# Four tokens of a page to a partition, with the mask's columns in the same order

## What was changed

A new function `quad_of` takes the place of `pages_of` for keys and values (the indexer's keys stay with `pages_of`). Page k of a group of four lands in partitions 32k to 32k + 31, four successive tokens to a partition; the transfers are issued in the order 0, 2, 1, 3. Partition p of a group then holds tokens 4p to 4p + 3. The columns of the mask row are written in that order.

```diff
+        def quad_of(eng, dst, cache, b, p0, s):
+            at0 = b * PAGES + p0
+            _, four = nc.values_load_multi_w_load_instructions(
+                ptab[0:1, at0:at0 + 4], [eng.engine], min_val=0, max_val=POOL - 1,
...
+            for k in (0, 2, 1, 3):
+                eng.dma_start(dst[32 * k:32 * k + 32], cache[0, bass.ds(four[k], 1)].rearrange(
+                    "a (p t) g d -> p (a t g d)", t=4)).then_inc(s, 16)
...
-                pages_of(sp, lambda k: k_slot(n)[:, k, :], cache_k, 2 * q + s, 4 * ch, 4, s_kp[n % 8])
+                quad_of(sp, k_slot(n).rearrange("p t d -> p (t d)"), cache_k, 2 * q + s, 4 * ch, s_kp[n % 8])
...
-                        pages_of(pool, lambda k: Vp[:, s, 4 * part + k, :], cache_v, 2 * q + s, 4 * part, 4, s_vp[2 * part + s])
+                        quad_of(pool, Vp[:, s, 4 * part:4 * part + 4, :].rearrange("p t d -> p (t d)"), cache_v, 2 * q + s, 4 * part,
+                                s_vp[2 * part + s])
...
-                link(TS(biasD[:, 0:PAST], scD[:, 0:PAST], TAKEN_LIM, BLOCKED, ALU.is_ge, ALU.mult))
+                link(TS(biasD[:, 0:PAST].rearrange("p (c t r) -> p c r t", t=4, r=128),
+                        scD[:, 0:PAST].rearrange("p (c r t) -> p c r t", t=4, r=128), TAKEN_LIM, BLOCKED, ALU.is_ge, ALU.mult))
```

More of the change, by code:

```diff
@@ L567, in pages_of @@
                     "a s g d -> s (a g d)" if len(cache.shape) == 5 else "a s d -> s (a d)")).then_inc(s, 16)
+        def quad_of(eng, dst, cache, b, p0, s):
+            at0 = b * PAGES + p0
+            _, four = nc.values_load_multi_w_load_instructions(
+                ptab[0:1, at0:at0 + 4], [eng.engine], min_val=0, max_val=POOL - 1,
+                skip_runtime_bounds_check_because="the table holds pages of the pool and the transfer checks its own bounds")
+            for k in (0, 2, 1, 3):
+                eng.dma_start(dst[32 * k:32 * k + 32], cache[0, bass.ds(four[k], 1)].rearrange(
+                    "a (p t) g d -> p (a t g d)", t=4)).then_inc(s, 16)
         def part_of(t):
```

## The computation

```python
sc = _index_scores(qi, wi, ki_all)
_, idx = lax.top_k(jnp.where(causal, sc, -jnp.inf), n_sel)
...
logits = jnp.einsum('btkgd,btjkd->btkgj', qg, k_sel, ...) * (HEAD_DIM ** -0.5)
p = jax.nn.softmax(jnp.where(valid, logits, -jnp.inf), axis=-1)
o = jnp.einsum('btkgj,btjkd->btkgd', p, v_sel)
```

## The kernel as it stood

| what | value |
|---|---|
| time, median of 3 runs | 2890.55 us (2887.62 to 2891.82) |
| profiled execution, own time | 2892.03 us |
| its span | 2890.3 us |
| TensorE busy | 2715.7 us, 94% of the span |
| VectorE busy | 1971.4 us, 68% |
| ScalarE busy | 1184.4 us, 41% |
| GpSimd busy | 1690.9 us, 59% |
| moved by DMA | 409.60 MB, mean 142 GB/s |
| value pages | 128 transfers of 128.0 KB, median 4.0 us to landing |
| key pages | 128 transfers of 128.0 KB, medians 2.2 to 3.1 us |

### Profiler output for the unedited kernel

One profiled execution on the slowest core, in us unless ns is written; L12 is line 12 of the kernel. 1 busy time (PEld: TensorE's weight loads), 2 busy tenths in 40 slices (PEclk: granted clock), 3 DMA queues, 4 the chain that ended last, 5 costly groups with the idle time before them and its releaser, 6 DMA issues.

```text
span 2890.3 us, 51984 instructions
## 1 busy us (share of the span) xinstructions
PE 2715.7 (94%) x19888; PEld 2471.6 (86%) x19888; DVE 1971.4 (68%) x2793; ACT 1184.4 (41%) x2223; POOL 1690.9 (59%) x1974
## 2 busy tenths in 40 slices
PE   5897999999989779998999999999999999999998
PEld 2595588889964549997999999999999988999998
DVE  2426699996867543226777777777777765677896
ACT  2313323332115432215555555555555555444432
POOL 0143354443330064446777777777777777888893
PEclk9899999999979989998999999999999999999999
DMA  9722255652258683442244333433334345534534
GB/s 347 266 74 74 70 181 169 184 169 74 72 180 297 204 267 107 123 136 74 73 126 122 120 117 111 132 112 118 120 116 132 112 145 149 146 102 137 146 121 144
DMA packets 534799, 409.60 MB, mean 142 GB/s; under 512 B 31928, under 2 KB 482132, under 8 KB 533972
## 3 DMA queue, kind: packets, MB, share of 16 engines
q1 hardware_dynamic: 508482, 363.25, 41.3%
q10 hardware_dynamic: 17387, 24.04, 2.7%
q0 software_dynamic: 8704, 19.27, 2.2%
HBM read 372.69 MB, written 34.50 MB: 141 GB/s over the span
## 4 chain that ended last, share of the span: by engine, by line
PE 75%; DVE 12%; POOL 5%; DMA 3%; issue 3%; ACT 2%; SPq 0%; ACTq 0%; DVEq 0%; POOLq 0%
PE ps L2218 32%; PE ps L1574 21%; PE ps L2167 8%; POOL wlo L1011 4%; PE ps L2180 2%; PE ps L1608 2%; DMA raw<-in_w_ada 2%; DVE yb L2497 1%; DVE ye L2500 1%; PE ps L1629 1%; DVE prod L2481 1%; DVE scP L2394 1%; PE ps L1816 1%; PE ps L2018 1%; PE ps L1772 1%
## 5 line engine op out<-in xcount | busy, mean ns | idle before, releaser
L1011 POOL TENSOR_TENSOR wlo<-raw,whi 128x256 fp32r<-128x256 f32 x992 | 960.1, 998 | 288.2 <-ACT whi L1394 287.4
L962 POOL TENSOR_TENSOR wlo<-raw,whi 128x256 fp32r<-128x256 f32 (+1 forms) x424 | 359.2, 877 | 467.2 <-ACT whi L1061 467.1
L1394 ACT ACTIVATE whi<-raw 128x512 fp32r<-128x512 f32 x620 | 387.4, 629 | 446.0 <-PE ps L2218 206.7
L1574 PE MATMUL ps<-XH,whi 128*128 128x288 f32 (+1 forms) x1760 | 391.6, 304 | 14.6 <-POOL wlo L962 8.7
L2218 PE MATMUL ps<-XH,whi 128*128 128x288 f32 x1344 | 397.6, 296 | 6.4 <-POOL wlo L1011 6.4
L2218 PE MATMUL ps<-XH,wlo 128*128 128x288 f32 x1344 | 397.6, 296 | 0.0
L2218 PE MATMUL ps<-XL,whi 128*128 128x288 f32 x1344 | 397.6, 296 | 0.0
L2218 PE MATMUL ps<-x1R,whi 128*128 128x288 f32 x1344 | 396.3, 295 | 0.0
L1574 PE MATMUL ps<-XL,whi 128*128 128x288 f32 (+1 forms) x1760 | 378.6, 296 | 0.0
L1574 PE MATMUL ps<-XH,wlo 128*128 128x288 f32 (+1 forms) x1760 | 378.0, 296 | 0.0
L2167 PE MATMUL ps<-fH,whi 128*128 128x288 f32 x1120 | 335.4, 299 | 25.5 <-POOL wlo L1011 17.5
(11 more groups left out here) (418 smaller groups left out, 5584.0 us busy)
## 6 DMA issues: line engine op xcount, KB each, us to landing
raw<-in_w_up SPq DMA_DIRECT2D x176, 512.0 KB, 4.1
raw<-in_w_ada SPq DMA_DIRECT2D x152, 512.0 KB, 4.8
raw<-in_w_down SPq DMA_DIRECT2D x160, 256.0 KB, 3.7
raw<-in_w_in SPq DMA_DIRECT2D x68, 512.0 KB, 5.8
Vp<-in_cache_v POOLq DMA_DIRECT2D x128, 128.0 KB, 4.0
raw<-in_w_out SPq DMA_DIRECT2D x32, 512.0 KB, 4.0
fR<-f_far ACTq DMA_DIRECT2D x28, 576.0 KB, 5.1
f_far<-four SPq DMA_DIRECT2D x40, 288.0 KB, 2.7
```

What stands on the lines that cost most here:

```text
L962: last = G.tensor_tensor(l[:, a:a + width // 4], raw_of(u, m)[:, a:a + width // 4], h[:, a:a + width // 4].bitcast(F32), ALU.subtract)
L1011: last = G.tensor_tensor(lp[:, a:a + 256], src[:, a:a + 256], hp[:, a:a + 256].bitcast(F32), ALU.subtract)
L1394: A.activation(w_half(whi, i, p, h), form_of(p)[:, h * 512:h * 512 + 512], ACT.Copy).then_inc(s_hi, 1)
L1574: ins = mm(dst[:, t, :], wt, x(k0 + k, t), start=st, stop=sp_)
```

## Measured

New time over old: 1.0057, so slower.

The changed kernel took 2905.67 us (median of 6 runs, 2902.72 to 2914.00) beside 2890.23 us for the kernel before (6 runs). The ratio, taken over all runs, is 1.0057, with a 95% interval of 1.0041 to 1.0073; the two medians alone give 1.0053, or 15.4 us. The forecast was 2889.0 us with a range to 2895.0 us, so the time lies outside it, on the slow side. One execution of one of the experiments, 4174.74 us at a granted clock of 0.58 with the mask read at a stride, was in a slow state and is left out of the ratios.

The account below looks back on a forecast made before the run. TensorE, waiting for no page, was taken to pace the decoding stage, and the prompt's softmax the stretch before it. Terms of 0 (decoding), 0 (mask) and -1.5 us (before it) gave 2889.0 us, range 2882.0 to 2895.0 us.

Parts of the forecast that it names:

- the decoding stage: Where decoding sequences attend, about 960 to 1095 us: earlier pages or fewer descriptors shorten no wait on the path; 0.
- rival: Decoding stage: pages on 32 partitions land late, TensorE waits 1 us at each of 16 key steps; about 2907 us, slower 0.13.
- The term before 960 us: From 823 us, gating products wait 5.9 us for weights; larger runs clear the way, a quarter counted: -1.5 us.
- The mask: VectorE's mask instruction, 1.22 us, may take twice that written at a stride; extra 1.2 us absorbed by 2.05 us idle: 0.

## Looking back

### Why the prediction was wrong

**The main cause.** The changed kernel is slower by 0.57% (0.41 to 0.73%), about 15 us, because a page that lands on 32 neighbouring partitions is written at a lower rate. Over 15 us in which the transfers were hardly ever idle, the rate fell from 345 to 230 GB/s. By these rates the 8.39 MB of keys and values of a pair of sequences take 36 us in place of 24 us, while TensorE's work on a pair takes 29 us. TensorE ran dry in the second of the four pairs, where it waited 9.6 us for value pages. Of the 18.9 us that the profiled execution lost, 12.0 us arose in the value products of that pair. With the pages changed and the mask left alone, the kernel was already slower by 0.56%; with 1 KB pieces on the same 32 partitions it was slower by 0.58%, and with 4 KB pieces on every fourth partition it was not slower (-0.01%), so it is the partitions and not the length of the pieces.

The Trainium skill, page "SBUF — State Buffer", section "Door 1: The DMA port swizzle (why `[64,N]` ≈ `[32,N]`)", states that the ways into SBUF go by bits of the partition number, so that partitions 0 to 31 reach 8 of 16 ports and 0 to 63 no more than those. By that rule, the traces agree: 230 GB/s on 32 neighbours, 225 GB/s on 64, 241 GB/s on every second of 64, and 331 GB/s on every fourth of 128, which takes in both halves.

**The step that failed: the decoding stage was put at 0, because no row showed TensorE waiting for a page, so that a page that lands earlier would shorten no wait.** It was right that nothing waited for a page before, and that nothing could be gained: with pieces of 4 KB on every fourth partition the kernel took 2891.34 us, ratio 0.9999 (0.9984 to 1.0014). But the sum had no term for a page that lands later; that case stood only as a rival, with a chance of 0.13 for a slower kernel. Nothing waiting says only that there is slack, and the slack was small: 24 us of transfers in a pair of 29 us. The trace before had this, in a DMA share of 1.05 over 15 us of that stage. The 172.2 us that GpSimd idled for a free buffer were no sign of slack: 159.6 us of them are one wait, for the first pair's buffers, and the last of the second pair's values was issued at 1027.7 us, 3.4 us before the products that read that pair's values began at 1031.1 us.

**The term before 960 us had the wrong sign.** It was put at -1.5 us, for shorter transfers in the way of the conditioning weights. From the first value transfer to the first key transpose it takes 139.7 to 141.3 us with values landing as before, and 141.4 to 145.9 us with the new landing, in four kernels each, one profile of each. The waits of the products for those weights grew as well, from 5.9 to 9.3 us, but they do not explain it: with 4 KB pieces on every fourth partition these waits were 11.4 us, and the stretch took 140.9 us. What lengthens it stays open.

**The mask was mis-sized.** Its term was 0, since an instruction of twice 1.22 us would add only 1.2 us, and VectorE idled 2.05 us behind it. It took 5.45 us, and the first logits came 10.7 us after the first key transpose in place of 6.4 us. It is the strided write that costs: with the same elements read at a stride of four and written in order, the instruction took 2.03 us and the delay was gone, and four instructions that read at a stride of 128, the stride of the write, took 2.58 us together. In the time this term is too small to be seen: the mask alone measured +0.09% (-0.04 to +0.22%), and added to both pages it changed the ratio from 1.0056 to 1.0057.

**The rival had the right size by luck.** The slower case was put at 2907 us, with 1 us lost at each of the 16 key steps. The time came out at 2905.67 us, but no key step waited for a page in the profile; all 9.6 us were waits for values. Still the keys' landing seems to weigh more: keys alone cost 0.34% (0.24 to 0.44%), values alone 0.16% (0.01 to 0.32%), intervals that overlap. With new keys and the new mask, but values loaded as before, TensorE waited 7.4 us for values; with new keys alone, 2.7 us. Keys and values come by two queues, and slow writes for one leave less for the other: with new keys and the new mask the two together moved 255 GB/s, and a value page took a median of 6.5 us to land in place of 4.6 us.

The same page of the Trainium skill, section "Can I just issue two DMAs to hit both halves?", says that transfers to the two halves do not add up their rates. By that, the order of issue should not matter, and the runs agree, though both queues load side by side in either order: in the order 0, 1, 2, 3 the ratio was 1.0059 (1.0039 to 1.0079), beside 1.0057 in the order 0, 2, 1, 3.

**The clock seems to have taken and given back a little.** While TensorE waited in the second pair, its clock fell: it was granted 1.00, that is 2.4 GHz, from 1037.4 to 1039.6 us, and 0.50, that is 1.2 GHz, from 1046.1 to 1046.7 us. After the waits it was still 0.50, from 1051.0 to 1059.5 us. At the third pair's value products the changed kernel was 20.8 us late, 2.5 us more than at the end of the waits; that the clock alone made these 2.5 us is not shown. In the last pair's value products it was granted 2.4 GHz throughout, where the kernel before had 0.68 of it (4.1 us in place of 5.8 us). One row of the kernel before (from and to, length, busy us and counts of the five engines, granted clock, DMA share, GB/s), then rows of the changed kernel:

```profile
1084.80:1090.60 5.80, 5.80 (x136) 5.08 (x136) 0.00 (x0) 0.00 (x0) 5.74 (x9) 0.68 0.25 75
```

```profile
1051.00:1053.50 2.50, 2.50 (x37) 1.62 (x37) 0.00 (x0) 0.00 (x0) 1.81 (x4) 0.50 1.00 238
1053.50:1059.50 6.00, 5.98 (x26) 3.51 (x26) 2.96 (x9) 0.89 (x2) 4.49 (x10) 0.50 1.04 251
...
1105.30:1109.40 4.10, 4.05 (x136) 3.58 (x136) 0.00 (x0) 0.00 (x0) 3.98 (x6) 1.00 0.02 6
```

**Not settled:** how much of the mask's delay of 3.8 to 4.3 us survives to the end; what lengthens the stretch before the first key transpose; where the kernel with 1 KB pieces on the 32 partitions loses its 0.58%, since TensorE waited only 3.3 us for pages in its profile; and whether 32 partitions at every second place of one half, as slow a landing by the profile, really lose less (0.33%, 0.17 to 0.49%) than 32 neighbours (0.57%, 0.41 to 0.73%), since the intervals overlap.

### What to carry to other kernels

Before changing where a transfer lands, set the bytes of a repeating step against its time at the rate that the saturated stretch shows; if nothing waits for the transfers but they fill most of the step, a slower landing can make the transfers the limit. Fewer and longer pieces were no gain in themselves here: see which partitions one transfer reaches, and let it reach both halves of all 128. Where an instruction has to reorder, try the stride on the read side: on VectorE here it cost less than half of what the strided write cost.

### What the runs showed of the hardware that was not expected

- A DMA share of 1.05 stood beside 345 GB/s and beside 230 GB/s: the share counts the time that packets are under way, and writes at the lower rate fill it as well.
- The size of the piece did not matter here: 230 to 251 GB/s with 4 KB and 245 GB/s with 1 KB on the same 32 partitions, 345 GB/s with 1 KB and 331 GB/s with 4 KB over all of them (there at a DMA share of 0.96).
- GpSimd's issue of a page took 536 ns with 128 pieces and 489 ns with 32 pieces on neighbouring partitions, but 526 ns with 32 pieces on every fourth partition: the number of pieces alone does not set it.
- VectorE's instruction on 64x2048 elements took 1.22 us with both sides in order, 2.03 us reading float32 at a stride of four, and 5.45 us writing 2-byte elements at a stride of 128; reading float32 at a stride of 128, in four instructions of a quarter each, took 2.58 us.
